# Compressing the cached keys and values inside the attention rounds instead of ahead of the first layer

## What was changed

The compression ahead of the first layer is taken out with its splits and its page loads. For each sequence 32 plain fp32 matmuls of 128 columns (no split, 512 in all) now run in one go inside a round: those of the keys in the SWA rounds, between the values of unit 1 and the values of unit 2, those of the values at the end of the NSA rounds. Sequence 0 of each runs ahead of the rounds, in the place of the filler matmuls there. The bias is 64 one-column matmuls in the last SWA round. The gelu and the second layer of the keys follow in one piece before the third mixer's output; for the values, the gelu is spelled out on ACT and POOL in each NSA round (square, cube, tanh, product), and 4 matmuls make the second layer. x and the first weight chunks are loaded first, x in two halves; 16 matmuls of ones open PE. The PE program of six SWA rounds is unrolled. Several tiles move to other places in SBUF, and the gathered NSA pages share the stream's two raw buffers, so two chunks of NSA's output weights load only in the last rounds. Unit 0 of SWA's scores contracts over all 128 rows with masked queries.

```diff
+        def compress(pe, out, w1, slot, part):
+            per = 4 * N_SUB // PARTS
+            for m in range(per * part, per * part + per):
+                ht, c, k = m // (2 * N_SUB), m // N_SUB % 2, m % N_SUB
+                subs = slot[:, :, :].rearrange("p r (g n k) -> p k g r n", g=2, k=N_SUB)[:, k]
+                mm = pe.matmul(out[:, 256 * ht + 1 - c:256 * ht + 1 - c + P], w1[:, N_SUB * c + k, P * ht:P * ht + P],
+                               subs, start=(c == 0 and k == 0), stop=(k == N_SUB - 1),
+                               skip_group_check=(c == 1))
+            return mm
...
         SWA_ROUND = (
-            ("next", 0, "scores mask"), ("next", 1, "scores"), (0, "turn copies"), (1, "turn"), (2, "turn"),
+            ("next", 0, "scores mask"), ("next", 1, "scores"), (2, "hold"), (0, "turn copies"), (1, "turn"),
+            (2, "turn"), 
             ("next", 0, "negate"), (0, "values"), ("next", 2, "scores"), (1, "copies"), ("next", 1, "mask"),
-            (1, "values"), ("next", 1, "negate"), (2, "copies"), ("next", 2, "mask"),
+            (1, "values"), (0, "past"), (1, "past"), (2, "past"), (3, "past"), (4, "past"), (5, "past"), (6, "past"), (7, "past"),
+            ("next", 1, "negate"), (2, "copies"), ("next", 2, "mask"),
...
-            pe_in_turning(pe, st, swa_turns, between={1: turn_values}, fill=fill)
-            fill(9)
+            def key(b, part):
+                if part == 0:
+                    pe.wait_ge(w1k_landed, 16 * 8)
+                    pe.wait_ge(page_landed[KEY_SLOT[b]], 16 * NPAGES * (1 + (b >= 6)))
+                    if b:
+                        pe.wait_ge(key_held, b)
+                mm = compress(pe, bank[0], w1_k, page_slot[KEY_SLOT[b]], part)
+                if part == PARTS - 1:
+                    mm.then_inc(key_made, 1)
...
+            pe_in_turning(pe, st, swa_turns, between={1: turn_values}, fill=first_half)
+            for part in range(PARTS // 2, PARTS):
+                key(0, part)
...
+            def past(V, part, r, k):
+                if r < NB - 1:
+                    key(r + 1, part)
+                else:
+                    bias(part)
...
         NSA_ROUND = (
-            (2, "inverse"), (0, "values"), (2, "exps block_probs importance"), (0, "remainder"), (2, "block_scores"),
+            (2, "inverse"), (0, "values"), (2, "exps block_probs importance"), (2, "hold cube"), 
+            (0, "remainder"), (2, "block_scores"),
...
+            ("next", 1, "maxima"), ("next", 2, "scores"), (2, "gelu"), (2, "combine"), ("next", 1, "negate"),
+            ("next", 0, "inverse gate scale"),
+            ("next", 2, "mask negate"), (2, "value_copy"), ("next", 1, "inverse"), (2, "outs"), ("next", 1, "gate scale"),
+            ("next", 0, "turn copies"), (2, "remainder values"),
+            (0, "past"), (1, "past"), (2, "past"), (3, "past"), (4, "past"), (5, "past"), (6, "past"), (7, "past"))
...
+            def past(V, part, r, k):
+                if not (isinstance(r, int) and r == NB - 1):
+                    if part == 0:
+                        pe.wait_ge(value_held, r + 1)
+                    value(r + 1, part, k)
+
+            def combine(V, u, r, k):
+                pe.wait_ge(value_step, 4 * r + 4)
+                pe.wait_ge(no_lo, V - 1)
+                for m in range(4):
+                    mm = pe.matmul(bank[7][0:64, P:2 * P], past_h[:, m // 2, m % 2, :], w2z[:, 1, m // 2, m % 2, :],
+                                   start=(m == 0), stop=(m == 3))
+                mm.then_inc(value_cmp, 1)
...
+            def hold(V, u, r, k):
+                act.wait_ge(value_made, r + 1)
+                for ht in range(2):
+                    at = 256 * ht + 1
+                    z = act.activation(past_v[:, ht, :], bank[4][:, at:at + P], ACT.Identity, bias=cmp_bias[:, 1, ht:ht + 1])
+                z.then_inc(value_held, 1)
+                act.wait_ge(value_held, r + 1)
+                act.activation(past_t[:, :, :], past_v[:, :, :], ACT.Square, scale=CUBIC).then_inc(value_squared, 1)
...
+            def cube(V, u, r, k):
+                z, t = past_v[:, :, :], past_t[:, :, :]
+                pool.wait_ge(value_squared, r + 1)
+                pool.tensor_tensor(t, t, z, ALU.mult).then_inc(value_step, 1)
+                pool.wait_ge(value_step, 4 * r + 1)
+                pool.tensor_tensor(t, t, z, ALU.add).then_inc(value_step, 1)
...
         @block.sync
         def _(sp):
-            if "nsa" in kinds:
-                sp_past_first(sp)
-            sp.dma_start(const[:, :], A["const"]).then_inc(const_landed, 16)
+            sp.dma_start(const[:, 0:FIRST], A["const"][:, 0:FIRST]).then_inc(const_landed, 16)
             sp.dma_start(gains[:, :, :], A["gains"]).then_inc(const_landed, 16)
-            sp.dma_start(x[:, :, :], A["x_t"]).then_inc(x_landed, 16)
+            for i in range(2):
+                at = slice(KT // 2 * i, KT // 2 * (i + 1))
+                sp.dma_start(x[:, at, :], A["x_t"][:, at, :]).then_inc(x_landed[i], 16)
+                if i == 0:
+                    sp_chunk(sp, 0)
+            sp_chunk(sp, 1)
...
         @block.tensor
         def _(pe):
             for name in pe_primed:
                 pe.nop().then_inc(name, PRIME)
-            if "nsa" in kinds:
-                pe_past(pe)
             pe.wait_ge(const_landed, 32)
+            for _ in range(16):
+                pe.matmul(bank[7][:, 0:P], cst("ones"), cst("ones"), start=True, stop=True)
             for st in stages:
+                if st is stages[2]:
+                    pe.wait_ge(rest_landed, 16)
                 pe_stage[st["kind"]](pe, st)
             pe_final(pe)
```

More of the change, by code:

```diff
@@ L103 @@
             ("ffn", 2, 0), ("sc",), ("ffn", 2, 1), ("ffn", 3, 0), ("nsa",), ("ffn", 3, 1)]
+FIRST = COLS["ident"][0]
+N_SUB = PAGE // 16
 N_PAIR = PAGE // 2
+PARTS = 8
+CUBIC = 0.044715 ** 0.5
+TANH = (2 / np.pi) ** 0.5
 def program(nc, A, O, schedule):
@@ L206, in program @@
         const_landed = sem("const_landed")
-        x_landed = sem("x_landed")
+        rest_landed = sem("rest_landed")
+        x_landed = [sem(f"x_landed{i}") for i in range(2)]
         raw_landed = [sem(f"raw_landed{s}") for s in range(RAW)]
@@ L282, in sp_stream @@
                 return
+            if st["kind"] == "ffn_in" and st["ffn"] == 2:
+                sp.wait_ge(mix_stored["cm"], 16)
+                with sp.Fori(0, 8) as i:
+                    for c in range(2):
+                        sp_chunk(sp, n0 + c, i, 2)
+                    sp_w1_k(sp, i, 2)
+                with sp.Fori(8, 11) as i:
+                    for c in range(2):
+                        sp_chunk(sp, n0 + c, i, 2)
+                return
+            if st["kind"] == "mix_out" and st["mixer"] == "swa":
+                for c in range(3):
+                    sp_chunk(sp, n0 + c)
+                sp_swa_past(sp)
+                sp_chunk(sp, n0 + 3)
+                return
+            if st["kind"] == "mix_out" and st["mixer"] == "nsa":
+                sp_nsa_out(sp, st)
+                return
             peel = RAW if n0 == 0 else 0
@@ L288, in sp_stream, with act_split @@
                 sp_chunk(sp, n0 + chunks - 1)
-        def act_split(act, n, i=0, step=0, k=KT):
+        def act_split(act, n, i=0, step=0, k=KT, halves=(0, 1)):
             act.wait_ge(raw_landed[n % RAW], landed(n) + 16 * (step // RAW) * i)
             one = n in narrow and not step
-            for half in range(1 if one else 2):
+            for half in halves[:1 if one else 2]:
                 if n >= RAW:
@@ L300, in act_split, with dve_split @@
                                raw[:, n % RAW, 0:k, P * half:P * half + P], ACT.Copy).then_inc(hi_ready, 2 if one else 1)
-        def dve_split(dve, n, i=0, step=0, k=KT):
+        def dve_split(dve, n, i=0, step=0, k=KT, halves=(0, 1)):
             one = n in narrow and not step
-            for half in range(1 if one else 2):
+            for half in halves[:1 if one else 2]:
                 s = (2 * n + half) % HALVES
@@ L565, in program, with past_keys @@
             n_mixer += st["kind"] == "mix_out"
+        def past_keys(pe):
+            pe.wait_ge(w2_landed, 16)
+            pe.wait_ge(key_gelu, 2)
+            for m in range(4):
+                hid = past_z[:, m // 2, :, 64 * (m % 2):64 * (m % 2) + 64]
+                mm = pe.matmul(bank[5][:, :], w2z[:, 0, m // 2, m % 2, :], hid, start=(m == 0), stop=(m == 3))
+            mm.then_inc(keys_made, 1)
         def pe_mix_out(pe, st):
@@ L589, in act_mix_out @@
                     act_split(act, n0 + c + RAW)
+                if st["mixer"] == "sc" and c == 0:
+                    act.wait_ge(keys_made, 1)
+                    act.activation(kcmp_s[:, :, :].rearrange("p b n -> p (b n)"), bank[5][:, :], ACT.Copy)
         def dve_mix_out(dve, st):
@@ L935, in program @@
         act_primed, dve_primed, pool_primed, pe_primed = [], [], [], []
+        n_pages = A["pool_cmp"].shape[0]
```

(259 more changed lines are left out.)

330 lines of the change are left out of this document (76 added, 254 removed).

## The computation

```python
def _nsa_compress(kf, w1, pe, w2):        # kf: 1,024 cached rows, 2 groups of 64
    n_parts = NSA_CMP_LEN // NSA_CMP_STRIDE           # 32 // 16 = 2
    n_cmp = (tk - NSA_CMP_LEN) // NSA_CMP_STRIDE + 1  # 63
    n_sub = n_cmp + n_parts - 1                       # 64
    sub = kf[:, :n_sub * NSA_CMP_STRIDE].reshape(b, n_sub, NSA_CMP_STRIDE, g, d)
    hid = 0.0
    for m in range(n_parts):
        rows = slice(m * NSA_CMP_STRIDE, (m + 1) * NSA_CMP_STRIDE)
        part = jnp.einsum('bnpgd,pdh->bngh', sub + pe[rows][:, None, :], w1[rows])
        hid = hid + part[:, m:m + n_cmp]              # 256 hidden
    return jax.nn.gelu(hid) @ w2

def _mixer_nsa(...):
...
    full = rows if past is None else jnp.concatenate([past.astype(rows.dtype), rows], axis=1)
    k_cmp = _nsa_compress(full[:, :, 0], cmp_w1[0], cmp_pe[0], cmp_w2[0])
    v_cmp = _nsa_compress(full[:, :, 1], cmp_w1[1], cmp_pe[1], cmp_w2[1])
...
```

## The kernel as it stood

| what | value |
|---|---|
| time, median of 3 (lowest to highest) | 2611.84 us (2611.72 to 2612.91) |
| span of the profiled execution | 2610.6 us |
| PE busy | 2528.1 us, 97% |
| DVE busy | 1409.1 us, 54% |
| ACT busy | 1330.2 us, 51% |
| POOL busy | 784.7 us, 30% |
| DMA | 366.26 MB, 140 GB/s in the mean |

### Its profile

The page is one execution under the profiler, slowest core; times in us unless marked ns, Lnnn a source line. Parts: engine busy times, 40 slices in busy tenths (PEclk is TensorE's granted clock), DMA queues, the critical chain, the costliest instruction groups (busy, mean ns, idle before and its releaser), DMA issues.

```text
span 2610.6 us, 50167 instructions
## 1 busy us (share of the span) xinstructions
PE 2528.1 (97%) x17589; PEld 2471.5 (95%) x17589; DVE 1409.1 (54%) x2213; ACT 1330.2 (51%) x1998; POOL 784.7 (30%) x810
## 2 busy tenths in 40 slices
PE   6999999999999998999999999999999998889998
PEld 6999998999999995999999999999999997679997
DVE  6455455654455457654455456644454456766543
ACT  4565443655465336565366433565365434755542
POOL 2333232333133222333233225333133211113331
PEclk8999999999999998999999999999999999889999
DMA  6234443444443440343444343443444363214342
GB/s 221 83 139 145 149 152 112 154 145 142 148 161 145 149 173 21 142 149 141 149 158 148 135 157 145 146 156 142 153 145 156 144 230 116 62 51 159 145 148 98
DMA packets 66306, 366.26 MB, mean 140 GB/s; under 512 B 9154, under 2 KB 21762, under 8 KB 28290
## 3 DMA queue, kind: packets, MB, share of 16 engines
q1 hardware_dynamic: 64530, 356.58, 37.9%
q0 software_dynamic: 1536, 4.20, 0.5%
q10 hardware_dynamic: 144, 4.19, 0.4%
HBM read 361.98 MB, written 4.92 MB: 141 GB/s over the span
## 4 chain that ended last, share of the span: by engine, by line
PE 57%; DVE 2%; ACT 1%; issue 1%; SPq 0%; POOL 0%; DVEq 0%; DMA 0%; POOLq 0%; ACTq 0%
PE bank L326 53%; PE bank L1828 0%; ACT n_p L1914 0%; PE bank L1793 0%; PE bank L1177 0%; PE bank L1849 0%; PE bank L1832 0%; PE bank L1191 0%; PE bank L1806 0%; PE bank L1163 0%; DVE n_ps L2060 0%; PE bank L1844 0%; DVE n_p L2067 0%; DVE w_lo L308 0%; SPq L1706 0%
## 5 line engine op out<-in xcount | busy, mean ns | idle before, releaser
L299 ACT ACTIVATE w_hi<-w_raw 128x1024 fp32r<-128x1024 f32 (+1 forms) x641 | 658.2, 1037 | 744.6 <-PE bank L326 718.5
L326 PE MATMUL bank<-x_hi,w_hi 128*128 128x320 f32 x3336 | 1036.0, 311 | 0.0
L326 PE MATMUL bank<-x_lo,w_hi 128*128 128x320 f32 x3336 | 1030.8, 309 | 0.0
L326 PE MATMUL bank<-x_hi,w_lo 128*128 128x320 f32 x3336 | 1030.8, 309 | 0.0
L308 DVE TENSOR_TENSOR w_lo<-w_raw,w_hi 128x1024 fp32r<-128x1024 f32 (+1 forms) x641 | 833.9, 1336 | 259.9 <-ACT w_hi L299 259.8
L326 PEld LDWEIGHTS bank<-x_hi,w_hi 128*128 128x128 f32 x3336 | 626.3, 188 | 2.1 <-issue 0.6
L326 PEld LDWEIGHTS bank<-x_hi,w_lo 128*128 128x128 f32 x3336 | 626.3, 188 | 1.3
L326 PEld LDWEIGHTS bank<-x_lo,w_hi 128*128 128x128 f32 x3336 | 626.2, 188 | 0.0
L326 PE MATMUL bank<-h_hi,w_hi 128*128 128x320 f32 x1664 | 518.0, 311 | 10.6 <-POOL h_lo L776 5.1
L326 PE MATMUL bank<-h_lo,w_hi 128*128 128x320 f32 x1664 | 516.7, 311 | 0.0
L326 PE MATMUL bank<-h_hi,w_lo 128*128 128x320 f32 x1664 | 516.7, 311 | 0.0
(11 more groups left out here) (294 smaller groups left out, 2076.7 us busy)
## 6 DMA issues: line engine op xcount, KB each, us to landing
w_raw<-stream SPq DMA_DIRECT2D x289, 1024.0 KB, 4.8
w_raw<-stream SPq DMA_DIRECT2D x32, 768.0 KB, 4.1
n_sel<-pool_sel SPq DMA_DIRECT2D x64, 128.0 KB, 2.1
w_raw<-cmp_w SPq DMA_DIRECT2D x4, 1024.0 KB, 9.2
pages<-pool_cmp SPq DMA_DIRECT2D x32, 128.0 KB, 5.0
pages<-pool_cmp POOLq DMA_DIRECT2D x32, 128.0 KB, 5.0
w_new<-cmp_w ACTq DMA_DIRECT2D x1, 4096.0 KB, 13.9
const<-const SPq DMA_DIRECT2D x1, 1533.0 KB, 10.8
```

What stands on the lines that cost most here:

```text
L299: act.activation(w_hi[:, (2 * n + half) % HALVES, 0:k, :], raw[:, n % RAW, 0:k, P * half:P * half + P], ACT.Copy).then_inc(hi_ready, 2 if ...
L326: mm = pe.matmul(acc, w[:, s, kk, :], a[:, k0 + kk, :], start=(first and kk == 0 and w is w_hi and a is act_hi), stop=(last and kk == k - ...
```

## Expected

TensorE was taken to bound the kernel almost everywhere, except where the rounds let it pause. From 2612 us, minus 117 us for the removed head, plus 98 us net added work, came 2593 us, between 2570 and 2616 us.

## On the chip

New time over old: 1.0511, so slower.

The changed kernel takes 2746.12 us (2744.95 to 2746.91) against 2611.78 us of the kernel before: a ratio of 1.0511, 95% interval 1.0495 to 1.0527. It is 134 us slower, where 19 us faster had been forecast.

The account below looks back on a forecast made before the run.

Parts of the forecast that it names:

- so the pitch is about 0.222 us a matmul: New compressing matmuls in the rounds: one plain fp32 matmul is two records, priced from timings of eight and eighteen records.
- The term of 114 us: Added TensorE work: 512 plain fp32 matmuls of 128 columns, in 16 runs of 32, at about 0.222 us each.
- the way to the slower side: New matmuls reading every eighth float cost 1.5 times 0.222 us: 57 us on top, 2650 us; one chance in ten.
- The second term: Added TensorE work for the bias: 64 one-column matmuls, an estimated 7 us.
- the new start of the first FFN: Start of the kernel with the head removed: first FFN matmul at 13 us instead of 130.14 us, giving back 117 us.
- 1.0 us of pause off each SWA round and 1.9 us off each NSA round: TensorE pauses taken off in seven SWA and seven NSA rounds, 20 us in all.
- the frame of the sum: Whole kernel: 2612 us, less 117 us for the removed head, plus 98 us net added work, gives 2593 us.

## Afterwards

### Why the prediction was wrong

**The main cause.** The kernel was forecast to become 19 us faster and became 134 us slower, above all because its 512 new matmuls read every eighth float of a page as the moving operand (the one that streams past the loaded weights). At that distance a record, half a plain fp32 matmul, takes 0.236 us instead of 0.113 us. With the page laid out in runs of 8 floats, and nothing else changed, the kernel took 2621.57 us instead of 2746.12 us, and the two groups of matmuls 118.9 us instead of 243.2 us. So 124.6 of the 134 us were this read; even without it the change gained nothing, since the kernel before took 2610.51 us beside it. With every second float for the keys and every fourth for the values the two groups took 59.4 and 114.9 us: two floats in each 16 bytes go at full pace, one at about half. This agrees with the Trainium skill (page "SBUF — State Buffer", section "Door 1: The DMA port swizzle"), which wants at least two hits on a 16-byte line for full bandwidth; the price on a matmul's moving operand, 1.9 to 2.1 times, comes from the runs here.

**The step that failed.** The prediction priced the new matmuls (the pitch is the time from one start to the next), "so the pitch is about 0.222 us a matmul", from rows of plain fp32 matmuls whose operands lie side by side: a second layer of the compression and a filler matmul. The shape and the type were the same, the access pattern was not. The term of 114 us was 243 us. The read of every eighth float was named as the way to the slower side, with one chance in ten and 1.5 times the price; the measured price was 2.1 times. The kernel before had no matmul that reads pages so. Its head read the pages in this order too, but on ScalarE and VectorE, whose splits wrote a tile in the order of the matmul. Dropping the split dropped this reordering as well.

**The second term.** The 64 one-column matmuls of the bias were estimated at 7 us and took 24 us. The prediction gave no row for the estimate. The trace of before held a price, since it has such one-column records with 128 weight columns in its head:

```profile
58.29 1.10 PE L1559 MATMUL bank<-one_col,bias_part 128*128 128x1 f32 x8 [2.20 <-DVE bias_part L1617]
59.25 0.56 PE L1525 MATMUL bank<-pair_hi,w_hi 128*128 128x252 f32 x1
```

Eight take 0.96 us up to the next instruction, 0.12 us each: as much as a record of 128 columns (0.113 us), so the number of columns does not set the price. The weight loads are busy throughout the stretch of the bias, 10.00 of 10.00 us and 13.70 of 13.70 us; that they set the pace is likely, but no run varied them. 128 such records are 15 us; the rest is the clock, whose granted level was 1.00 at the start of the stretch and 0.50 in its second half. With the page in runs of 8 floats and 60 of these 64 matmuls left out, which leaves most of the bias out, the kernel took 2595.99 us.

**What was right.** The prediction put the new start of the first FFN at 13 us, and it came at 13.35 us; behind that start a granted clock of 0.53 (13.35 to 17.00 us) and two short waits cost 3 to 4 us that it did not count. The sum also took 1.0 us of pause off each SWA round and 1.9 us off each NSA round. In the SWA rounds this came as forecast: with the layout of runs, a round takes 12.2 us (903.84 to 916.06), 6.2 us more than the 6.0 us of before, with a run of 7.25 us in it. In the NSA rounds the size came, but not by filled pauses alone: a round of the changed kernel takes 31.15 us against 17.1 us, 14.1 us more, with a run of 15.1 us and a second layer of 1.0 us in it, so 2.0 us were gained. Yet new pauses of 1.14 and 0.47 us stand in it, and the granted clock over these rounds was 0.99 instead of 0.89. So the frame of the sum held. The kernel with that layout and almost no bias took 2595.99 us; the forecast of 2593 us without its 7 us for the bias would be 2586 us. The books, from a gain of 19 us to a loss of 134 us: the distance between the floats 124 us, the same matmuls at full pace 5 us (118.9 against 114), the bias 17 us, the start 3 us. That makes 149 of the 153 us; the last 4 us no run took apart.

### What to carry to other kernels

A price taken from another row holds only if type, shape and access pattern agree: before a matmul gets an operand that something else used to copy into order, look at how far apart its elements lie, and change the layout in memory if fewer than two floats of each 16 bytes are read. A matmul with one column is not nearly free: here it cost as much as one with 128 columns. When work is moved into pauses, compare the length of one piece with the length of the pause: here 1 to 2 us of pause met runs of 7 us at best, so most of the moved work was on the path whatever its place.

### What the runs showed of the hardware

- The moving operand of a plain fp32 matmul of 128 columns, 512 records: 59.4 us with runs of 8 floats, 59.4 us at every second float, 114.9 us at every fourth, 121.6 us at every eighth.
- A stretch of one-column fp32 matmuls without a pause lost the clock: 1.00 in its first 3.3 us, 0.70 in the mean of its first 10 us, 0.50 in the next 13.7 us, with PE and its weight loads busy all the time. In a run of 64 records with 128 columns the granted clock was 1.00 (window 2250.2 to 2265.3 us), even at the slow read. In one run it was 0.91 in the mean (window 887.9 to 903.0 us): there it was 0.50 before the run and rose early in it:

```profile
2250.20:2265.30 15.10, 15.10 (x68) 13.19 (x64) 0.93 (x5) 2.01 (x9) 0.29 (x1) 1.00 0.23 69
887.90:903.00 15.10, 15.10 (x67) 13.78 (x66) 2.03 (x11) 2.17 (x10) 0.77 (x4) 0.91 0.16 44
```
